# Compression products of the two layers in float32 on four column parts

## The diff under test

The compression weights and the blocks are no longer split. The 32 positions become 32 float32 products read straight from the raw tiles, position `pos` on column part `pos % 4` (32 columns of the array, 32 rows of the PSUM bank), so that four partial sums stand under each other in 128 rows. The turn is no longer a transpose but a product with a 128 x 32 matrix `fold` of four identities, made once from `ident`, which adds the four sums. The tiles that ScalarE and VectorE split two ahead of TensorE skip the two compression tiles; semaphore counts are changed to suit.

```diff
-OWN_DVE, OWN_ACT = 109, 7
+OWN_DVE, OWN_ACT = 108, 7
...
         def before_in_ring(i):
+            if i - T_LAYERS in (W_CMP + 2, W_CMP + 3):
+                return i - 4
...
+        def unsplit(i):
+            return i in PLAIN or i - T_LAYERS in (W_CMP, W_CMP + 1)
...
         def load_tile(sp, i, r=0, source=None):
             before = i - RAW_SLOTS if r else max(earlier_in_slot(i), default=None)
-            if before in PLAIN:
-                sp.wait_ge(tile_used, halves_of(before + 1))
+            if before is not None and unsplit(before):
+                sp.wait_ge(tile_used, halves_of(before + 1, r))
...
+            dve.tensor_reduce(fold, ident.rearrange("p (j c) -> p c j", j=4), AX.X, ALU.add).then_inc(fold_ready, 1)
...
# TensorE
-                    pe.wait_ge(prep_act, 10 + l * 13)
-                    for part in range(4):
-                        i = TB + W_CMP + part // 2
-                        pe.wait_ge(lo_ready, split_halves(i, r) + part % 2 + 1)
-                        for q, (a, b) in enumerate(passes(blk_hi, blk_lo, i)):
-                            if part == 0 and q == 2:
-                                pe.wait_ge(prep_dve, 8 + l * 9)
-                            for n in range(8 * (part % 2), 8 * (part % 2) + 8):
-                                pos = 16 * (part // 2) + n
-                                cols = slice(2 * NCP * pos, 2 * NCP * (pos + 1))
-                                last = pe.matmul(bank(4)[0:2 * NCP, 0:CMP_HID], a[:, cols], b[:, n * P:(n + 1) * P],
-                                                 start=(pos == 0 and q == 0), stop=(pos == 31 and q == 2))
-                        last.then_inc(tile_used, 1)
+                    pe.wait_ge(prep_dve, 7 + l * 8)
+                    for pos in range(CMP_BLOCK):
+                        i, n, part = TB + W_CMP + pos // 16, pos % 16, slice(pos % 4 * 2 * NCP, pos % 4 * 2 * NCP + 2 * NCP)
+                        if n == 0:
+                            raw_landed(pe, i, r)
+                        last = pe.matmul(bank(4)[part, 0:CMP_HID], cmp_blocks[:, 2 * NCP * pos:2 * NCP * (pos + 1)],
+                                         raw_tile(i)[:, n * P:(n + 1) * P], start=(pos < 4), stop=(pos >= CMP_BLOCK - 4),
+                                         tile_position=(0, part.start), skip_group_check=True)
+                        if n == 15:
+                            last.then_inc(tile_used, 2)
                     filler(G[9], 0, 2)
...
-                    pe.transpose(bank(5)[:, 0:P], hid_tm, ident).then_inc(prep_pe, 1)
+                    pe.wait_ge(fold_ready, 1)
+                    pe.matmul(bank(5)[:, 0:2 * NCP], hid_tm, fold, start=True, stop=True).then_inc(prep_pe, 1)
...
# ScalarE
-                high(act, TB + n + 2, r, parts)
+                high(act, TB + n + (4 if n in (W_CMP - 2, W_CMP - 1) else 2), r, parts)
...
-                    act.wait_ge(prep_dve, 7 + l * 9)
-                    nc.scalar.activation(blk_hi, slot(11)[:, 1024:2048], ACT.Copy).then_inc(prep_act, 1)
                     feed_gate(8)
-                    feed(W_CMP)
                     act.wait_ge(tile_used, halves_of(TB + W_CMP + 2, r))
-                    nc.scalar.activation(hid_tm[0:2 * NCP], bank(4)[0:2 * NCP, 0:CMP_HID], ACT.Copy)\
-                        .then_inc(prep_act, 1)
-                    feed(W_CMP + 1)
+                    nc.scalar.activation(hid_tm, bank(4)[:, 0:CMP_HID], ACT.Copy).then_inc(prep_act, 1)
...
# VectorE
-                low(dve, TB + n + 2, r, parts)
+                low(dve, TB + n + (4 if n in (W_CMP - 2, W_CMP - 1) else 2), r, parts)
...
-                    own.done(dve.memset(hid_tm, 0.0))
...
-                    dve.wait_ge(prep_act, 10 + l * 13)
-                    dve.tensor_tensor(blk_lo, slot(11)[:, 1024:2048], blk_hi.bitcast(f32), ALU.subtract)\
-                        .then_inc(prep_dve, 1)
                     feed(gate_tile(8))
-                    feed(W_CMP)
-                    feed(W_CMP + 1)
```

More of the change, by code:

```diff
@@ L118, in two_blocks @@
         layer_par = sb("layer_params", [P, N_LAYER_PARAMS])
-        extra = sb("extra", [P, 240])
+        extra = sb("extra", [P, 272])
         key_bias = sb("key_bias", [P, 2])
@@ L245, in two_blocks @@
         out_ready, stored = sem("out_ready"), sem("stored")
+        fold_ready = sem("fold_ready")
         hid_hi = sem("hidden_high")
@@ L375, in split_halves @@
         def split_halves(n, r=0):
-            return halves_of(n - sum(i < n for i in PLAIN), r)
+            return halves_of(n - sum(unsplit(i) for i in range(n)), r - 2 * (r // L_TILES))
         def load_tile(sp, i, r=0, source=None):
             before = i - RAW_SLOTS if r else max(earlier_in_slot(i), default=None)
-            if before in PLAIN:
-                sp.wait_ge(tile_used, halves_of(before + 1))
+            if before is not None and unsplit(before):
+                sp.wait_ge(tile_used, halves_of(before + 1, r))
             elif before is not None:
@@ L2230, in two_blocks @@
         c_mask = extra[:, 0:128].rearrange("p (t h n) -> p t h n", t=NT, h=4)
-        blk_hi, blk_lo = (m[:, 0:4, :].rearrange("p c t -> p (c t)") for m in (mid_hi, mid_lo))
+        cmp_blocks = slot(11)[:, 1024:2048]
+        fold = extra[:, 240:272]
         hid_tm = slot(11)[:, 256:256 + CMP_HID]
@@ L2324, in prepare @@
                         filler(11, 0, 2)
-                    pe.wait_ge(prep_act, n + 1 + l * 13)
-                    pe.wait_ge(prep_dve, n + 1 + l * 9)
+                    pe.wait_ge(prep_act, n + 1 + l * 12)
+                    pe.wait_ge(prep_dve, n + 1 + l * 8)
                 elif kind == "B":
                     pe.wait_ge(l_shift, 3 + l * NG)
-                    pe.wait_ge(prep_dve, 4 + l * 9)
+                    pe.wait_ge(prep_dve, 4 + l * 8)
                     stage = slot(11)[:, 0:640].rearrange("p (t n) -> p t n", t=NT)
@@ L2338, in prepare @@
                     pe.wait_ge(l_out, 4 + l * NG)
-                    pe.wait_ge(prep_act, 5 + l * 13)
+                    pe.wait_ge(prep_act, 5 + l * 12)
                     pe.wait_ge(layer_in, 48 + l * 48)
@@ L2349, in prepare @@
                     filler(G[3])
-                    pe.wait_ge(prep_act, 7 + l * 13)
-                    pe.wait_ge(prep_dve, 5 + l * 9)
+                    pe.wait_ge(prep_act, 7 + l * 12)
+                    pe.wait_ge(prep_dve, 5 + l * 8)
                     q, kk = heads(0, MQK), heads(384, MQK)
@@ L2356, in prepare @@
                     filler(G[4])
-                    pe.wait_ge(prep_act, 8 + l * 13)
-                    pe.wait_ge(prep_dve, 6 + l * 9)
+                    pe.wait_ge(prep_act, 8 + l * 12)
+                    pe.wait_ge(prep_dve, 6 + l * 8)
                 elif kind == "cmp":
@@ L2371, in prepare @@
                     filler(G[8])
-                    pe.wait_ge(prep_act, 10 + l * 13)
-                    for part in range(4):
-                        i = TB + W_CMP + part // 2
-                        pe.wait_ge(lo_ready, split_halves(i, r) + part % 2 + 1)
-                        for q, (a, b) in enumerate(passes(blk_hi, blk_lo, i)):
-                            if part == 0 and q == 2:
-                                pe.wait_ge(prep_dve, 8 + l * 9)
-                            for n in range(8 * (part % 2), 8 * (part % 2) + 8):
-                                pos = 16 * (part // 2) + n
-                                cols = slice(2 * NCP * pos, 2 * NCP * (pos + 1))
-                                last = pe.matmul(bank(4)[0:2 * NCP, 0:CMP_HID], a[:, cols], b[:, n * P:(n + 1) * P],
-                                                 start=(pos == 0 and q == 0), stop=(pos == 31 and q == 2))
-                        last.then_inc(tile_used, 1)
+                    pe.wait_ge(prep_dve, 7 + l * 8)
[8 more added lines that the diff above has]
+                            last.then_inc(tile_used, 2)
                     filler(G[9], 0, 2)
-                    pe.wait_ge(prep_act, 11 + l * 13)
-                    pe.transpose(bank(5)[:, 0:P], hid_tm, ident).then_inc(prep_pe, 1)
+                    pe.wait_ge(prep_act, 10 + l * 12)
+                    pe.wait_ge(fold_ready, 1)
+                    pe.matmul(bank(5)[:, 0:2 * NCP], hid_tm, fold, start=True, stop=True).then_inc(prep_pe, 1)
                     filler(G[9], 2, 3)
-                    pe.wait_ge(prep_act, 12 + l * 13)
+                    pe.wait_ge(prep_act, 11 + l * 12)
                     for half in range(2):
@@ L2395, in prepare @@
                     filler(G[9], 3, 4)
-                    pe.wait_ge(prep_act, 13 + l * 13)
-                    pe.wait_ge(prep_dve, 9 + l * 9)
+                    pe.wait_ge(prep_act, 12 + l * 12)
+                    pe.wait_ge(prep_dve, 8 + l * 8)
             def scores(g):
@@ L2683, in layer_act @@
             exps(3)
-            act.wait_ge(prep_dve, 3 + l * 9)
+            act.wait_ge(prep_dve, 3 + l * 8)
```

(6 more changed lines are left out.)

## The computation

```python
def compress_blocks(tok, pos_emb, w1, b1, w2, b2):
    B, S, Dk = tok.shape
    n_cmp = (S - NSA_CMP_BLOCK) // NSA_CMP_STRIDE + 1
    idx = np.arange(n_cmp)[:, None] * NSA_CMP_STRIDE + np.arange(NSA_CMP_BLOCK)[None, :]
    blocks = tok[:, idx] + pos_emb
    hid = jax.nn.gelu(blocks.reshape(B, n_cmp, NSA_CMP_BLOCK * Dk) @ w1 + b1)
    return hid @ w2 + b2
    ...
    k_cmp = compress_blocks(kc, pos_emb[0], w1[0], b1[0], w2[0], b2[0])
    v_cmp = compress_blocks(vc, pos_emb[1], w1[1], b1[1], w2[1], b2[1])
```

## Baseline

| | |
|---|---|
| median time | 1185.87 us (3 runs, 1185.84 to 1186.59) |
| span of the profiled execution | 1184.9 us |
| busy share of the span: TensorE, its weight loads | 96%, 83% |
| busy share: VectorE, ScalarE, GpSimd | 64%, 56%, 4% |
| share of the chain that ended last: TensorE | 74% |
| share of the chain: VectorE, ScalarE, DMA, issue | 14%, 5%, 4%, 3% |

### One profiled run, no edit

The page is one execution under the profiler, slowest core; times in us unless marked ns, Lnnn a source line. Parts: engine busy times, 40 slices in busy tenths (PEclk is TensorE's granted clock), DMA queues, the critical chain, the costliest instruction groups (busy, mean ns, idle before and its releaser), DMA issues.

```text
span 1184.9 us, 18935 instructions
## 1 busy us (share of the span) xinstructions
PE 1138.9 (96%) x7763; PEld 988.8 (83%) x7763; DVE 753.4 (64%) x1071; ACT 667.7 (56%) x1106; POOL 47.1 (4%) x55
## 2 busy tenths in 40 slices
PE   6999999998999999999989999999999999999997
PEld 6987799997988886776767878999987888899995
DVE  5848988676899832322275656565696647555686
ACT  6458857744667841222255576565645658556553
POOL 1000000000001100000010000000010000000010
PEclk9999999999999999999999999999999999999999
DMA  9852452455479999999985444353345454335331
GB/s 336 306 200 72 141 178 76 140 178 178 172 267 309 358 376 336 387 387 387 363 308 186 168 149 173 113 178 126 130 142 186 153 209 142 121 131 179 111 139 53
DMA packets 118534, 244.19 MB, mean 206 GB/s; under 512 B 5249, under 2 KB 7329, under 8 KB 117552
## 3 DMA queue, kind: packets, MB, share of 16 engines
q1 hardware_dynamic: 113088, 228.44, 55.4%
q0 software_dynamic: 4160, 11.93, 2.8%
q10 hardware_dynamic: 1200, 2.61, 0.7%
HBM read 237.48 MB, written 9.44 MB: 208 GB/s over the span
## 4 chain that ended last, share of the span: by engine, by line
PE 74%; DVE 14%; ACT 5%; DMA 4%; issue 3%; SPq 0%; DVEq 0%; POOLq 0%; ACTq 0%
PE psum L610 29%; PE psum L534 12%; PE psum L1345 5%; DVE weights_low L410 5%; PE psum L1355 4%; PE psum L549 3%; PE psum L2470 2%; PE psum L1396 2%; PE psum L2487 2%; PE psum L1335 2%; PE psum L2407 1%; PE psum L2458 1%; DMA arena<-in_w_expert_gate 1%; ACT weights_high L401 1%; DVE arena L3037 1%
## 5 line engine op out<-in xcount | busy, mean ns | idle before, releaser
L410 DVE TENSOR_TENSOR weights_low<-weights_raw,weights_high 128x1024 fp32r<-128x1024 f32 x284 | 342.3, 1234 | 146.7 <-ACT weights_high L401 135.7
L401 ACT ACTIVATE weights_high<-weights_raw 128x1024 fp32r<-128x1024 f32 x284 | 293.8, 1055 | 166.4 <-PE psum L610 67.5
L610 PE MATMUL psum<-act_high,weights_high 128*128 128x256 f32 x928 | 270.3, 291 | 3.0 <-ACT arena L2507 1.7
L610 PE MATMUL psum<-act_high,weights_low 128*128 128x256 f32 x928 | 262.4, 283 | 0.0
L610 PE MATMUL psum<-act_low,weights_high 128*128 128x256 f32 x928 | 262.3, 283 | 0.0
L610 PEld LDWEIGHTS psum<-act_high,weights_high 128*128 128x128 f32 x928 | 177.4, 191 | 9.1 <-issue 4.8
L610 PEld LDWEIGHTS psum<-act_high,weights_low 128*128 128x128 f32 x928 | 177.7, 191 | 0.6 <-issue 0.5
L610 PEld LDWEIGHTS psum<-act_low,weights_high 128*128 128x128 f32 x928 | 177.5, 191 | 0.0
L534 PE MATMUL psum<-weights_high,act_high 128*128 128x512 f32 (+1 forms) x320 | 127.9, 400 | 3.9 <-DVE weights_low L410 3.9
L534 PE MATMUL psum<-weights_low,act_high 128*128 128x512 f32 (+1 forms) x320 | 124.6, 389 | 0.0
L534 PE MATMUL psum<-weights_high,act_low 128*128 128x512 f32 (+1 forms) x320 | 124.5, 389 | 0.0
(11 more groups left out here) (484 smaller groups left out, 2143.3 us busy)
## 6 DMA issues: line engine op xcount, KB each, us to landing
weights_raw<-in_w_in SPq DMA_DIRECT2D x52, 1024.0 KB, 5.3
weights_raw<-in_w_merge SPq DMA_DIRECT2D x32, 1024.0 KB, 5.1
weights_raw<-in_w_expert_gate SPq DMA_DIRECT2D x20, 1024.0 KB, 8.5
weights_raw<-in_w_expert_up SPq DMA_DIRECT2D x20, 1024.0 KB, 8.7
arena<-in_w_expert_down SPq DMA_DIRECT2D x18, 1024.0 KB, 12.0
weights_raw<-in_w_expert_down SPq DMA_DIRECT2D x14, 1024.0 KB, 6.6
weights_raw<-in_w_out SPq DMA_DIRECT2D x12, 1024.0 KB, 5.0
arena<-in_w_expert_gate SPq DMA_DIRECT2D x12, 1024.0 KB, 11.6
```

What stands on the lines that cost most here:

```text
L401: nc.scalar.activation(hi_tile(i)[:, half_at(part, n)], raw_tile(i, n)[:, cols], ACT.Copy)\
L410: dve.tensor_tensor(lo_tile(i)[:, half_at(part, n)], raw_tile(i, n)[:, cols], hi_tile(i)[:, half_at(part, n)].bitcast(f32), ALU.subtract). ...
L610: last = pe.matmul(pair(g)[:, s * SEQ:(s + 1) * SEQ], b[:, k * 512 + s * P:k * 512 + (s + 1) * P], a[:, 4 * h + k, :], start=(h == 0 and k ...
```

## On the chip

The edit saved 0.61% of the run time.

| | before | changed |
|---|---|---|
| median time | 1185.86 us (4 runs, 1185.71 to 1186.59) | 1179.32 us (4 runs, 1178.65 to 1181.39) |
| ratio, 95% interval | | 0.9939, 0.9927 to 0.9950 |
| span of the profiled execution | 1184.9 us | 1176.8 us |
| TensorE busy | 1138.9 us | 1129.3 us |
| VectorE, ScalarE busy | 753.4, 667.7 us | 741.7, 658.2 us |

The kernel became faster, by the ratio 7.2 us and by the two medians 6.5 us. The predicted time was 1181.4 us, in a range of 1178.4 to 1183.4.

The account below looks back on a forecast made before the run. The prediction took TensorE as the bound where the change acts. Per layer 5.76 - 3.43 - 0.11 = 2.2 us saved, in two layers 4.4 us, gave 1181.4 us, between 1178.4 and 1183.4.

Parts of the forecast that it names:

- TensorE bounds this stretch: Around each layer's compression, TensorE is the bound: 96 split products run as one 5.76 us piece without idle time before it.
- The price of a float32 product of 128 columns on its part: In the compression, 0.213 us a product; without any overlap 32 of them and the turn take 6.9 us, giving 1188.2 us.
- Four parts written product by product then overlap by two as well: In each layer's compression, four column parts overlap only by two: 0.107 us a product, 3.43 us for 32.
- the failed reading: On TensorE, a product's second record runs beside the next one's first; a third record must wait, since records go in order.
- the right alternative: In the compression, all four parts overlap: 32 products take 1.7 us, and the kernel 1178.0 us.
- The term: The compression's 32 float32 products on TensorE, put at 3.43 us a layer in place of 5.76 us.
- The turn was put at 0.11 us more: Behind the compression, the turn as a float32 product of two records costs 0.11 us more than its present 0.11 us.
- The saving forecast: Per layer, 5.76 - 3.43 - 0.11 = 2.2 us saved on TensorE; in two layers 4.4 us.
- the work taken from ScalarE and VectorE earns nothing: Copy, rest of the blocks and four half splits lie off the path; blocks are ready about 1.8 us before TensorE wants them.
- the later release of the raw slots adds nothing: The next weight load now waits for TensorE, but its tile is wanted well later, so nothing is added.

## Looking back

### Why the prediction had the direction right and the gain too small

The main cause: the 96 split products of a layer's compression, 5.76 us of TensorE time on the path, became 32 float32 products that run side by side on four column parts in 1.88 us. With the same products on one part a compression takes 7.11 us and the kernel 1190.1 us against 1187.0 us before in the same session, so it is the parts, not the float32 type or the dropped splits, that make the kernel faster.

- That TensorE bounds this stretch, without idle time before the compression, was right. In the first layer 3.63 of the 3.88 us that the compression saved are still there 12 us later, behind two attention steps, and a second profiled execution of the changed kernel shows 3.61 us in the second layer (23.28 to 19.67 us). Two layers make 7.2 us, and so does the measured ratio.
- The price of a float32 product of 128 columns on its part, 0.213 us (two records of 0.107 us), was nearly right: 32 of them make 6.8 us, and 7.11 us were measured with all on one part.
- The step that failed is "Four parts written product by product then overlap by two as well", 3.43 us for 32 products. They overlap by four: 1.88 us. The prediction had seen that records of two-part products start in pairs, and read each pair as the second record of one product beside the first of the next, with everything behind a waiting record held back. The total time on two parts can't tell this from full overlap: that reading gives 3.4 us for 32 products and so does full overlap, and 3.62 us were measured. But the first records of a sequence can, and the trace of the kernel before had them: by the failed reading the first record of the first product starts alone, and there the first two start together, at 452.14 us, with nothing of their kind before them. With two products in a row on each part the failed reading wants 5.4 us; 1.96 us were measured. The prediction had named the right alternative (1.7 us for four overlapping parts, 1178.0 us) but gave the sum to the other. The row of the kernel before (start us, us, engine, line, operation, tiles, count):

```profile
452.14 0.65 PE L1396 MATMUL psum<-arena 128*64 128x512 f32 x2
```

- The term was too large by 3.43 - 1.88 = 1.55 us a layer, 3.1 us in all. The turn was put at 0.11 us more; it costs 0.03 us more, and the gate pieces behind compression and turn cost 0.15 and 0.08 us more, which had no term. The saving forecast was 2.2 us a layer; it is 3.6 us. That the measured 1179.3 us still lies in the stated range, 1178.4 to 1183.4 us, is in part luck: with four parts overlapping in full the prediction's own sum is 1178.0 us, below that range, and what brought the time inside it are costs that had no term (1.88 us in place of 1.7, the gate pieces) and the spread of the runs.
- That the work taken from ScalarE and VectorE earns nothing was right as far as the traces go: ScalarE is busy for 9.5 us less and VectorE for 11.7 us less, and in the kernel before TensorE waited for no split around the compression.
- That the later release of the raw slots adds nothing held in one of two profiled executions. In the other the load took 7.66 us, ScalarE waited for it ahead of the exponentials, and TensorE lost 0.6 us. The prediction had looked only at when TensorE wants the tile, not at what stands behind the split in ScalarE's order. In the second execution the load began at the same point (1061.00 against 1061.07 us) and came faster, with 396 and 394 GB/s in place of 309 and 297 between 1064 and 1068 us, and nothing waited. So it takes the later release and a slow load together, as far as two traces show; no run took the release away.
- The 1.3 us by which the profiled executions lead already ahead of the first compression are no part of the explanation; kernels with the same steps up to there differ by up to 4 us at that point.

On one, two and four column parts the 32 products took 7.11, 3.62 and 1.88 us. The Trainium skill, in "TensorEngine Tiling (Array Packing)", section "Key Properties", says that tiles of the array work independently and can load weights and multiply in parallel. The traces agree with it. The Trainium skill, in "TensorE: Matmul & The Clock Gate", section "The mechanism", has matmuls start and end in strict program order. Taken for each record, that is the reading that failed here: the 1.96 us with two float32 products in a row on a part, and the four starts within 0.04 us there, decide against it for this case.

### What to carry to other kernels

Float32 products whose stationary operand has 32 columns are worth putting on four column parts, with neighbours in program order on different parts: four parts took 1.88 us where one took 7.11 us, and the same four parts with eight products in a row on each took 5.88 us (128 moving columns, 32 products). Before three split products are traded for float32, price the trade without the parts too: here it would have lost 7.11 - 5.76 = 1.35 us a compression. When a trace of two-way overlap fits two theories, look at how its first records start, ask which of them four ways would separate, and put the distance between them into the range.

### What the runs showed of the hardware that had not been expected

- Four column parts overlap almost in full: 29 ns a record against 111 ns on one part, a factor of 3.8. On one part a record starts every 0.11 us; on four parts four records start within 0.02 us, again every 0.11 us.
- The overlap outlives a short run on one part: 1.88, 1.96, 4.26 and 5.88 us with one, two, four and eight products in a row. This fits records that wait for a busy part, three to a part, without holding back the others. The starts in the traces show the same: with two products in a row (four records to a part) four records start within 0.04 us, and with eight in a row (16 records to a part) the first record of the second part starts together with the 13th of the first. Which part a record ran on is inferred from the 0.11 us that a part needs for each.
- Work behind the float32 products pays a little: the next gate piece takes 3.07 us, on one part and on four, in place of the 2.92 us behind the split products. That is not the price of the parts: behind other float32 products, on the whole array, such a piece takes 3.06 us (row at 801.55 us below, changed kernel). The turn costs 0.14 us from 128 rows and 0.33 us from 32 rows as the chain of the run on one part shows:

```profile
800.52 1.03 PE psum L2477 x8
801.55 3.06 PE psum L617 x24
```

```profile
792.46 3.07 PE psum L617 x24
795.53 0.33 PE psum L2394 x2
795.86 1.62 PE psum L617 x12
```
